# Five edits at four stage seams of a decoder step: shift rows, memset wait, first gathers and rearrangement, FFN start

**Profile.** One profiled execution on the slowest core, in us unless ns is written; L12 is line 12 of the kernel. 1 busy time (PEld: TensorE's weight loads), 2 busy tenths in 40 slices (PEclk: granted clock), 3 DMA queues, 4 the chain that ended last, 5 costly groups with the idle time before them and its releaser, 6 DMA issues. The chain is left out here.

```text
span 3479.5 us, 68800 instructions
## 1 busy us (share of the span) xinstructions
PE 3232.1 (93%) x28367; PEld 2967.8 (85%) x28367; DVE 1963.2 (56%) x2519; ACT 1223.5 (35%) x1832; POOL 541.3 (16%) x641
## 2 busy tenths in 40 slices
PE   6999999899779998788789969999999999999997
PEld 6999999888767787554449959999999999999997
DVE  4444342233266664256542277777777777777776
ACT  4333332132236664144312153333333333333333
POOL 3122120044523332553000010000000000000000
PEclk8999999999979998779899989999999999999999
DMA  6343343466464440754242412332333333323332
GB/s 197 98 132 117 104 126 101 116 191 149 91 230 194 193 192 14 204 141 103 77 161 85 109 43 92 99 109 91 104 104 98 106 95 98 110 91 100 108 97 92
DMA packets 485588, 413.92 MB, mean 119 GB/s; under 512 B 122226, under 2 KB 436816, under 8 KB 480696
## 3 DMA queue, kind: packets, MB, share of 16 engines
q1 hardware_dynamic: 465672, 294.06, 29.5%
q0 software_dynamic: 19152, 116.10, 9.3%
q10 hardware_dynamic: 512, 0.00, 0.0%
HBM read 373.39 MB, written 64.01 MB: 126 GB/s over the span
## 5 line engine op out<-in xcount | busy, mean ns | idle before, releaser
L2770 PE MATMUL d_ps<-f_t_hi,f_w_hi 128*128 128x260 f32 x2464 | 698.6, 284 | 34.6 <-DVE f_t_lo_r L3042 31.9
L2771 PE MATMUL d_ps<-f_t_lo_r,f_w_hi 128*128 128x260 f32 x2464 | 697.3, 283 | 0.0
L2770 PEld LDWEIGHTS d_ps<-f_t_hi,f_w_hi 128*128 128x128 f32 x2464 | 465.5, 189 | 35.7 <-issue 32.5
L2771 PEld LDWEIGHTS d_ps<-f_t_lo_r,f_w_hi 128*128 128x128 f32 x2464 | 465.8, 189 | 0.0
L2789 PE MATMUL d_ps<-f_hid_r,f_w_hi 128*128 128x260 f32 x2816 | 457.2, 283 | 0.0
L2832 ACT CAST f_w_hi<-f_raw 128x1024 fp32r<-128x1024 f32 x242 | 253.9, 1049 | 497.8 <-PE d_ps L2789 268.9
L2772 PE MATMUL d_ps<-f_t_hi,f_raw_r 128*128 128x260 f32 x1408 | 397.9, 283 | 0.0
L2789 PEld LDWEIGHTS d_ps<-f_hid_r,f_w_hi 128*128 128x128 f32 x2816 | 388.6, 188 | 0.0
L2913 DVE TENSOR_TENSOR f_raw_r<-f_raw,f_w_hi 128x1024 fp32r<-128x1024 f32 x242 | 298.0, 1231 | 49.8 <-ACT f_w_hi L2832 49.8
L53 PE MATMUL p_ps<-xh,p_w_hi 128*128 128x260 f32 (+1 forms) x1504 | 313.2, 290 | 1.2 <-PEq L116 1.2
L55 PE MATMUL p_ps<-xl,p_w_hi 128*128 128x260 f32 (+1 forms) x1504 | 308.7, 287 | 0.0
(11 more groups left out here) (491 smaller groups left out, 5765.8 us busy)
## 6 DMA issues: line engine op xcount, KB each, us to landing
p_w<-in_w_in SPq DMA_DIRECT2D x46, 1024.0 KB, 5.5
f_raw<-in_w_gate SPq DMA_DIRECT2D x88, 512.0 KB, 3.8
f_raw<-in_w_up SPq DMA_DIRECT2D x88, 512.0 KB, 3.8
f_raw<-in_w_down SPq DMA_DIRECT2D x66, 512.0 KB, 3.5
wo_raw<-in_w_o SPq DMA_DIRECT2D x16, 1024.0 KB, 5.3
f_sums<-in_w_down SPq DMA_DIRECT2D x22, 512.0 KB, 3.5
rk_chunks<-p_outb POOLq DMA_DIRECT2D x8, 1280.0 KB, 5.8
s_cur<-rk_chunks SPq DMA_DIRECT2D x8, 1280.0 KB, 6.8
```

The source lines that it names most:

```text
L2770: pe.matmul(out, w, xh, start=(m < 4 and k == 0), stop=False, skip_group_check=True)
L2771: pe.matmul(out, w, xl, start=False, stop=False, skip_group_check=True)
```

**Timings so far.**

| what | value |
|---|---|
| median time, 3 runs | 3484.25 us |
| profiled execution, its own time and span | 3481.15 us, 3479.5 us |
| mean granted TensorE clock | 0.954 |
| busy: TensorE, VectorE, ScalarE, GpSimd | 93%, 56%, 35%, 16% |
| chunk stage: memset of the states on VectorE; TensorE idle until then | 1.76 us (680.06 us); 7.29 us |
| start of first gather; median time of a gather to landing | 967.27 us; 14.1 us |
| VectorE: first and last operation on the heads after the root | 972.84 us; end 990.00 us |
| VectorE, start of the compression: cast and low part of w1 | 1.24 and 2.29 us |
| VectorE, then: two copies from the blank | 3.43 and 3.51 us |
| FFN: VectorE's scaling of a 128x2080 tile without GpSimd at work | 2.31 us |
| bytes moved per us from 24 to 52 us | 238 to 319 GB/s |

**Task.**

```python
xn = rms_norm(x, g_mix)                       # stage_norm
proj = xn @ w_in                              # stage_in_proj; samples also take
prev = shift @ w_in[:, :R_COLS]               # the 8 shift rows, not normalized
xr = token_shift(proj[..., :R_COLS], prev, mu)
y, S_fin = rwkv7 scan over time               # stage_rwkv_chunks (chunks of 64)
yn = (y - mean) * rsqrt(var + eps) * lnx_w + lnx_b
out = (yn + bonus) * gate                     # stage_rwkv_post (16 heads)
chunks = rows.reshape(B, N // 16, 16, 2, N_KV, 64)   # rows: pages of cache_cmp by page_table
part = einsum('bcjehd,esjdf->bcsehf', chunks, w1)    # stage_compress
h = part[:, :n, 0] + part[:, 1:n+1, 1] + pe_term
cmp = silu(h) @ phi_w2                        # then attention in three branches
x = x + concat(rwkv, nsa) @ w_o               # stage_out_proj
h = rms_norm(x, g_ffn)                        # stage_ffn
x = x + (silu(h @ w_gate) * (h @ w_up)) @ w_down
```

**Modification.** In the norm stage the shift rows are no longer copied to another tile ahead of their transposes, and the casts of two weight tiles are put behind the last two row tiles; one of the two low parts goes to the next stage. In the chunk stage TensorE's wait for the zeroed states is put behind the first chunk's first products. GpSimd's wait for the last store of the chunk stage goes into the post stage, in front of the first gather. There ScalarE casts w1, GpSimd takes its low part and issues the second gather, and ScalarE rearranges the first gather's rows; their buffers lie ahead of the stages. In the FFN VectorE takes two weight differences and one scaling from GpSimd.

```diff
@@ stage_norm, vector
-                        if q == 2 and i + 1 < NT:
+                        if q == 2 and i + 1 < 5:
                             scale(i + 1)
...
-                    if i in (3, 4):
-                        u = i - 3
+                    for u in ((0,) if i == len(tiles) - 1 else ()):
                         dve.wait_ge(g.w_high, u + 1)
                         dve.tensor_tensor(g.w_lo[:, u], g.w_raw[:, u], g.w_hi[:, u].bitcast(F32), ALU.subtract).then_inc(g.w_low, 1)
@@ stage_norm, scalar
-                    if i in (2, 3):
-                        u = i - 2
+                    if i >= len(tiles) - 2:
+                        u = i - (len(tiles) - 2)
                         act.wait_ge(g.w_loaded[u], 16)
                         act.copy(g.w_hi[:, u], g.w_raw[:, u]).then_inc(g.w_high, 1)
@@ stage_norm, tensor
-                    pe.wait_ge(xn_ready, i + 1)
+                        pe.wait_ge(xn_ready, i + 1)
+                    else:
+                        pe.wait_ge(loaded[i % 3], 16 * (i // 3 + 1))
+                    src = xnr[0:n, i % 2] if i < 5 else rows[0:n, i % 3]
@@ stage_in_proj, vector
                 step(dve.memset(reset[:, :, 0:1], 0.0))
+                low(1)
@@ stage_rwkv_chunks, tensor
-                pe.wait_ge(uv_zeroed, 1)
                 for c in range(CH + 1):
                     new, old = c < CH, c >= 1
                     if new:
                         gram(c)
                         turn_rows(c, 0, 1)
+                    if c == 1:
+                        pe.wait_ge(uv_zeroed, 1)
@@ stage_rwkv_chunks, gpsimd
-                pool.wait_ge(state_out, 16)
+                g.state_out = state_out
@@ stage_rwkv_post, gpsimd
                 pool.wait_ge(idx_ready, 1)
+                pool.wait_ge(g.state_out, 16)
                 compress_load(pool, g, 0, 0, 1)
+                pool.wait_ge(g.m_w1_high, 1)
+                pool.tensor_tensor(g.m_w1_lo[:], g.m_w1[:], g.m_w1_hi[:].bitcast(F32), ALU.subtract).then_inc(g.m_w1_split, 1)
+                compress_load(pool, g, 1, 1, 2)
@@ stage_rwkv_post, scalar
+                act.wait_ge(g.m_w_in, 16 * 4)
+                act.copy(g.m_w1_hi[:], g.m_w1[:]).then_inc(g.m_w1_high, 1)
                 for q in range(NPAIR):
                     act.activation(g.bonus_t[:, q, :], g.bonus_t[:, q, :], ACT.Identity, bias=vec[:, 1, q:q + 1]).then_inc(bonus_ready, 1)
+                act.wait_ge(g.m_loaded[0], 16)
+                for e in range(2):
+                    act.copy(g.m_kvr[:, e], g.m_kv[:, 0, :, e * 256:e * 256 + 256].rearrange(
+                        "p j (h d) -> p h j d", h=4)).then_inc(g.m_arranged[e], 1)
@@ stage_compress, gpsimd
-                compress_load(pool, g, 1, 1, 2)
-                arrange(0, 0, start=True)
                 refill(0, 0)
@@ stage_compress, vector
-                dve.wait_ge(w_in, 16 * 4)
-                step(dve.tensor_copy(w1_hi[:], w1[:]))
-                dve.tensor_tensor(w1_lo[:], w1[:], w1_hi[:].bitcast(F32), ALU.subtract).then_inc(w1_split, 1)
@@ stage_ffn, gpsimd
-                pool.tensor_tensor(weights_f(S3), a11, a21, ALU.subtract).then_inc(added, 1)
...
-                pool.tensor_tensor(weights_f(S4), a12, weights_f(S2), ALU.subtract).then_inc(added, 1)
...
-                pool.tensor_tensor(t_f[:, A12], t_f[:, A12], rstd[:, 0].unsqueeze(1).to_broadcast([P, KH, HC]),
-                                   ALU.mult).then_inc(b21_made, 1)
@@ stage_ffn, vector
                 scale(t(A11), 0, 1)
-                dve.wait_ge(added, 3)
+                dve.wait_ge(added, 2)
+                add(0, 0, S3)
                 low(0, 0)
...
-                dve.wait_ge(added, 4)
+                add(0, 0, S4)
                 low(0, 1)
-                dve.wait_ge(b21_made, 1)
+                scale(t(A12), 0, 4)
+                dve.wait_ge(normed, 4)
                 dve.wait_ge(t_made, 2)
```

More of the change, by code:

```diff
@@ L141, in scale @@
                     x = rows[0:n, i % 3, :]
[L142 to L146, removed]
+                    dve.wait_ge(root_ready, i + 1)
+                    step(dve.reciprocal(stat[0:n, i, 3:4], stat[0:n, i, 2:3]))
                     if i == 0:
@@ L150, in scale @@
                         dve.wait_ge(turned, 4 * (i - 1))
[L151 to L157, removed]
+                    dve.scalar_tensor_tensor(out=xnr[0:n, i % 2, :], in0=x, scalar=stat[0:n, i, 3:4],
+                                             in1=gain[0:n, :], op0=ALU.mult, op1=ALU.mult).then_inc(xn_ready, 1)
                 mean_square(0)
@@ L226, in _ @@
                             last = pe.transpose(ps[:, q, k * P:k * P + n],
-                                                xnr[0:n, i % 2, (4 * q + k) * P:(4 * q + k + 1) * P], g.ident[0:n, 0:n])
+                                                src[:, (4 * q + k) * P:(4 * q + k + 1) * P], g.ident[0:n, 0:n])
                         last.then_inc(turned, 1)
@@ L1342, in stage_compress @@
         w2 = sb("w2", [C, 2, C])
-        kvr = sb("kvr", [P, 2, 4, 16, C])
-        w1_hi, w1_lo = sb("w1_hi", [P, 2, JP, P], F32R), sb("w1_lo", [P, 2, JP, P], F32R)
+        kvr, w1_hi, w1_lo = g.m_kvr, g.m_w1_hi, g.m_w1_lo
         tb_hi, tb_lo = sb("tb_hi", [P, 4, 512], F32R), sb("tb_lo", [P, 4, 512], F32R)
@@ L1353, in stage_compress @@
         vo = sb("vo", [31, 256])
+        assert nc.sbuf_base <= g.m_low
         ps = ctx.enter_context(nc.psum_tensor("m_ps", [P, 8, 512], F32))
@@ L1356, in stage_compress @@
         p_in, chain = sem("p_in"), sem("chain")
-        arranged = [sem("arranged_k"), sem("arranged_v")]
+        arranged = g.m_arranged
         turned, dve_ev, act_ev, mm_done, part_ev = (sem(n) for n in ("turned", "dve_ev", "act_ev", "mm_done", "part_ev"))
-        w1_split, part_high = sem("w1_split"), sem("part_high")
+        w1_split, part_high = g.m_w1_split, sem("part_high")
         shifted, hid_ready, fin_done, fin_ev = (sem(n) for n in ("shifted", "hid_ready", "fin_done", "fin_ev"))
@@ L1400, in _, with arrange @@
             def _(pool):
-                def arrange(i, half, w=P, start=False):
+                def arrange(i, half, w=P):
                     for e in range(2):
@@ L1406, in arrange @@
                             pool.wait_ge(prompt_in, 16)
-                        if not start:
-                            pool.wait_ge(turned, i * T + JP * (2 * half + e - 1))
+                        pool.wait_ge(turned, i * T + JP * (2 * half + e - 1))
                         take_wait(g, pool)
@@ L2654, in stage_ffn @@
         th_done, tl_done = sem("th_done"), sem("tl_done")
-        b21_made = sem("b21_made")
         p1_kept, u2_made, u4_made, c22_made, c12_made, c21_made = (sem(n) for n in (
@@ L2729, in _ @@
             def _(pool):
-                a11, a12, a21, a22 = (weights_f(n) for n in (A11, A12, S3, A22))
+                a11, a21, a22 = (weights_f(n) for n in (A11, S3, A22))
                 wait_loaded(pool, 0, S3)
@@ L2736, in _ @@
                 pool.tensor_tensor(weights_f(S2), weights_f(S1), a11, ALU.subtract).then_inc(added, 1)
-                pool.tensor_tensor(weights_f(S3), a11, a21, ALU.subtract).then_inc(added, 1)
-                wait_loaded(pool, 0, A12)
-                pool.wait_ge(added, 2)
-                pool.tensor_tensor(weights_f(S4), a12, weights_f(S2), ALU.subtract).then_inc(added, 1)
-                pool.wait_ge(scaled, 4)
-                pool.wait_ge(rstd_ready, 2)
-                pool.tensor_tensor(t_f[:, A12], t_f[:, A12], rstd[:, 0].unsqueeze(1).to_broadcast([P, KH, HC]),
-                                   ALU.mult).then_inc(b21_made, 1)
                 clear_old(pool, g)
@@ L2870, in part @@
                         if isinstance(i, int) and i == 0 and 1 <= n <= 4:
-                            t_high(*((S1, t_made, 1), (A12, b21_made, 1), (S4, normed, 3), (A22, t_made, 4))[n - 1])
+                            t_high(*((S1, t_made, 1), (A12, normed, 4), (S4, normed, 3), (A22, t_made, 4))[n - 1])
                         if not last or n + 2 < W:
@@ L2902, in _ @@
                 t_high(S3, t_made, 3)
-                act.wait_ge(b21_made, 1)
+                act.wait_ge(normed, 4)
                 part(0, False)
@@ L3275, in compress_ahead @@
     g.m_ptf, g.m_grpf = place("ptf", NB * 2), place("grpf", 1)
+    g.m_kvr = place("kvr", 2 * 4 * 16 * C).rearrange("p (e h j d) -> p e h j d", e=2, h=4, j=16)
+    g.m_w1_hi, g.m_w1_lo = (place(n, 2 * 8 * P, F32R).rearrange("p (e q f) -> p e q f", e=2, q=8) for n in ("w1_hi", "w1_lo"))
+    g.m_low = at
+    g.m_arranged = [nc.alloc_semaphore("m_arranged_k"), nc.alloc_semaphore("m_arranged_v")]
+    g.m_w1_high, g.m_w1_split = nc.alloc_semaphore("m_w1_high"), nc.alloc_semaphore("m_w1_split")
     at = g.top
```

**Forecast.** TensorE, busy for 93% of the span, was taken to bind the kernel by its matmuls. Gains of 8.5, 1.7, 6 and 3 us were summed to 19 us of 3484.25, giving 3465 us, within 3453 to 3477 us.

**Outcome.** Change in run time: -0.55%.

The changed kernel takes 3462.4 us (median of 4 runs, 3455.88 to 3465.11) against 3485.42 us before (4 runs, 3475.49 to 3487.52): a ratio of 0.9945, 95% interval 0.9925 to 0.9964, that is 12.5 to 26 us less.

A forecast was written before the change was run, and what follows sets the result against it.

The forecast's parts named there:

- the store of the state: Heads to compression: the next stage no longer waits for this store; about 4 us of TensorE's 7.50 us gained.
- Norm to projection: Seam into the projection: casts last, shift rows turned from their own tile; start near 48 us, not 57.14 us; 8.5 us gained.
- Chunks: Chunk stage: first products no longer wait for the 1.76 us memset, VectorE's masks still follow it; 1.7 us gained.
- Heads to compression: Seam into the compression: store's wait gone, weight split moved ahead, ScalarE's rearranging copies fit behind VectorE's heads work; 6 us gained.
- its memsets: Compression start: ScalarE's first split, at 1001.56 us, stands behind VectorE's 3.53 us weight split and VectorE's memsets.
- The rival: Compression seam: second gather doubles the first's time, rearranging copies end near 1000 us, 10 us lost; 3487 us; slower 3%.
- GpSimd's low part of w1: Ahead of the compression: GpSimd's split slows VectorE by about 1 us.
- FFN: FFN start: VectorE's scaling takes 6.74 us overlapping GpSimd's 5.18 us, 2.31 us alone; two short additions come to VectorE; 3 us gained.

**Why the forecast held.**

The main cause of the shorter time is that TensorE starts three stages sooner: 9 us at the projection, 7.1 us at the compression (0.9 us of it from the store) and 3.6 us at the FFN, together 19.7 us by the traces, of 23 us by the medians (12.5 to 26 us by the interval). The forecast was 19 us, to 3465 us; measured were 3462.4 us. The total held, in part by luck: one step, the store of the state, was mis-sized by 3 us and another made up for it, and at the FFN most of the gain came from operations that the forecast did not name.

*Norm to projection, forecast 8.5 us: right.* It said that ScalarE's second weight cast would end the stage near 46 us and the projection start near 48 us. The cast ran from 45.99 to 47.89 us, waiting 3.23 us for its tile, so it ended 1.9 us later than said, and the first product came 0.3 us behind it, at 48.19 us instead of 57.14 us. In three kernels with these edits it came at 48.0 to 48.2 us, in five without them at 57.0 to 57.5 us. The weights land no sooner; the row work, which had stood behind the first of them, now runs while they come.

*Chunks, forecast 1.7 us: about right for the wait itself, hidden in the time.* With the moved wait alone the first product came 2.3 us sooner behind the stage's start and the first chunk, 46.7 us, was 1.3 us or more shorter than in six kernels without it; in the changed kernel, where the clock fell in that chunk, it was 50.9 us. And the stage's length ran from 260.1 to 269.0 us over eight kernels, in both orders of the wait, as the granted clock did or did not fall in one of its chunks. That is five times this term, and the runs can't show the term in the time: the whole change without it had a ratio of 0.9938 to the kernel before, with it 0.9945, and both intervals are some 0.004 to 0.005 wide.

*Heads to compression, forecast 6 us; measured 7.1 us, with a wrong share.* The forecast took about 4 us from the store of the state, which the next stage no longer waits for. That step failed: TensorE's wait at the heads fell by 0.9 us, from 7.50 to 6.61 us, and from the last state to the heads' first product it took 9.2 to 9.3 us in three kernels with the store's wait and 8.4 us in five without it. GpSimd had issued the store by 941.38 us, the stage began at 945.2 us all the same, and no run here shows what fills those 3.9 us. No instruction waits for the landing there any more, but the landing isn't ruled out as the cause: it came 3.7 us after the issue began at 940.51 us, so near 944.2 us.

The next seam shows a hold of that kind. Timeline of the changed kernel (GpSimd, SyncE, VectorE), then VectorE's first work of the same stage in the kernel before:

```profile
972.11 1.01 POOL L1328 DMA_INDIRECT m_kv<-in_cache_cmp_kv,m_idc  x1 [0.84 <-POOL m_idc L1325]
...
989.36 4.93 SPq L1386 DMA_DIRECT2D m_pe_in<-in_phi_pe  x4
...
989.43 0.07 DVE L1595 MEMSET m_blank<- 128x8 f32 x1 [2.53 <-PEq L1193]
```

```profile
990.79 1.24 DVE L1593 CAST m_w_hi<-m_w 128x2048 fp32r<-128x2048 f32 x1 [0.79 <-PEq L1197]
```

The second gather, now issued in the heads' stage, landed 16.9 us later, at 989.0 us, and the compression began 0.4 us behind it, though no instruction of the heads' stage waits for it. So it was in all three kernels that issue it there, and VectorE idled 2.3 to 3.1 us ahead of the compression in them, against 0.8 us in the five others. By these traces the early second gather makes the compression start 1.5 to 2.3 us later, and a stage seems to end only when the transfers that GpSimd issued have landed; neither was tried by itself.

In place of the store, the other part gave more: from the heads' first product to the compression's first weight product it took 53.2 to 54.6 us in three kernels without the edits and 47.4 to 48.0 us in three with all of them, some 6.2 us less. The forecast had counted VectorE's weight split and "its memsets" as VectorE's own work. They were not. Timelines of the kernel before, VectorE and then GpSimd:

```profile
994.41 3.43 DVE L1597 CAST m_part_hi<-m_blank 64x8 fp32r<-64x8 f32 x1
997.88 3.51 DVE L1597 CAST m_part_lo<-m_blank 64x8 fp32r<-64x8 f32 x1
```

```profile
992.89 8.47 POOL L1410 COPY m_kvr<-m_kv 128x4096 f32<-128x4096 f32 x2
```

The first of GpSimd's two copies took 4.93 us and ended at 997.82 us, the second at 1001.36 us. VectorE's two copies of 8 columns ended at 997.84 and 1001.39 us, each as one of GpSimd's did; with no GpSimd copy beside them they take 0.17 us. So GpSimd's rearrangement delayed TensorE twice, as its own producer and by holding VectorE's chain. The Trainium skill, page "SBUF — State Buffer", section "SBUF: two separate sides", says that GpSimd shares one pair of ports with VectorE under an exclusive lock, which a VectorE operation needs in a 2-port mode or with two inputs from SBUF: whichever starts first keeps the pair for the whole instruction, and the other waits. The trace agrees that the copies waited, with 3.43 us in place of 0.17 us; in which mode they ran it does not show. Moving the rearrangement alone made the stretch 47.3 us, moving the weight split alone 51.5 us. The first of these gains did not last by itself: at a mark 24 to 31 us on (ScalarE's second cast of a kept part), that kernel was 1.6 us ahead of the kernel before, the one with the weight split alone 3.7 us and the changed kernel 7.8 us.

The rival, that a second gather in flight would double the first one's time, so that the rearranging copies hold the stage's end, did not come: the first landed 14.2 us after its issue at 963.17 us, with the second issued at 972.11 us, and the copies ended at 984.47 us. What held the stage's end, by these traces, was the landing of the second gather. And GpSimd's low part of w1 slowed VectorE by 1.0 us, once (1.69 us for 0.70 us), as forecast.

*FFN, forecast 3 us; measured 3.6 us, most of it from elsewhere.* The forecast rested on one scaling by VectorE, 6.74 us beside GpSimd's 5.18 us, and on two short additions. That scaling began at 2035.42 us, when TensorE's first product, at 2035.65 us, had all it needed; it could only move the second product, which came 15.93 us behind the first instead of 16.86 us. That is 0.9 us: 4.4 us saved on the scaling, less 1.2 us for an addition and 2.3 us for the second scaling, which the forecast had left out of its sum. The other 2.7 us lie ahead of the first product, where TensorE's wait fell from 20.0 to 17.3 us. Timelines of the kernel before (VectorE, then GpSimd) and of the changed kernel (VectorE):

```profile
2021.39 3.98 DVE L3038 TENSOR_TENSOR f_t_lo<-f_t_lo,f_rstd 128x2080 f32<-128x2080 f32 x1 [0.19 <-ACT f_t_lo L2886]
2025.29 3.38 DVE L2913 TENSOR_TENSOR f_raw_r<-f_raw,f_w_hi 128x1024 fp32r<-128x1024 f32 x1
```

```profile
2020.84 2.35 POOL L2737 TENSOR_TENSOR f_raw<-f_raw 128x1024 f32<-128x1024 f32 x1
2023.15 4.44 POOL L2740 TENSOR_TENSOR f_sums<-f_raw,f_sums 128x1024 f32<-128x1024 f32 x1
```

```profile
2008.52 2.32 DVE L3029 TENSOR_TENSOR f_t_lo<-f_t_lo,f_rstd 128x2080 f32<-128x2080 f32 x1 [0.18 <-ACT f_t_lo L2877]
2010.76 1.22 DVE L2919 TENSOR_TENSOR f_raw<-f_raw 128x1024 f32<-128x1024 f32 x1
2011.89 1.22 DVE L2904 TENSOR_TENSOR f_raw_r<-f_raw,f_w_hi 128x1024 fp32r<-128x1024 f32 x1
```

Beside GpSimd's two weight differences, VectorE's first scaling and its low part of a weight tile took 3.98 and 3.38 us; without them 2.32 and 1.22 us, 3.8 us less, of which the difference that VectorE took over costs 1.22 us. These edits were not run alone, but the two stretches stand apart in the traces: 17.3 and 15.93 us in the two kernels with them, 20.0 and 16.9 us in the six without. So the forecast was right that GpSimd slows VectorE here, and its size held by luck.

**What to carry to other kernels.**

Before a slow small operation is counted as an engine's own work, look at what the engine that shares its ports does at the same time: two VectorE copies that ended with GpSimd's copies were waits here (3.43 us for 0.17 us). At a stage's seam, put the work that waits for late transfers last, and let an engine that idles prepare the next stage's first operand. A wait taken away at a seam is worth only the distance to the next wait: without the wait for the store the next stage began 0.9 us sooner, not 4 us. And look at which operations lie ahead of the stalled product: at the FFN the longest VectorE operation beside GpSimd gave 0.9 us, two shorter ones ahead of it 2.7 us.

**What the runs showed of the hardware that was not expected.**

TensorE's granted clock fell to 0.50 inside the chunk stage in four of eight traces, and the stage's length varied by 9 us with it (260.1 us at a mean clock of 0.99 to 269.0 us at 0.96). Ahead of one such fall TensorE had been busy for 3.1 to 3.2 us of each 4 us; in the kernel before it was as busy there, and the clock stayed at 1.00. A comparison of two single traces can hide a term of 2 us or invent one. With the rearrangement alone, a table of 16 KB that SyncE loads at the start of the compression, while two gathers were started beside it, came 3.14 us too late for TensorE; with the second gather started 17 us ahead of that stage there was no such wait. That the gathers delayed the table is argued from the order, and was not tried by itself. The compression began 0.4 us behind the landing of a gather that GpSimd had issued in the stage before, in three of three traces, without an instruction that waits for it.
